# Two-directional chunked state scan on one core: other PSUM banks for the block inverse's increments and the solve, and the last chunk's state products placed behind the growths of each level

## Chip, cores and metric

One NeuronCore of one Trainium2 chip. The metric is the device time of one execution in microseconds, the median of several runs. Everything is float32.

## What is computed

A two-layer diffusion backbone over 256 latent and 256 context tokens. Each layer has a Fourier branch, latent attention, a bidirectional RWKV-7 time mixing, gates, a merge, and a grouped mixture of experts. The change concerns the time mixing alone:

```
def wkv_scan(r, w, k, v, a, b, S0, reverse):
    def step(S, inp):
        rt, wt, kt, vt, at, bt = inp
        sa = jnp.einsum('bhvk,bhk->bhv', S, at)
        S = S * wt[:, :, None, :] + sa[..., None] * bt[:, :, None, :] + vt[..., None] * kt[:, :, None, :]
        return S, jnp.einsum('bhvk,bhk->bhv', S, rt)
...
    for d in range(2):
        w = -jax.nn.softplus(-(w0[d] + jnp.tanh(xw) @ w_up[d])) - 0.5
        decay = jnp.exp(-jnp.exp(w)).reshape(B, T, H, N)
        ...
        s_fin, yd = wkv_scan(rh, decay, kd, vh, -kk, kk * a, S0[d], reverse=(d == 1))
...
y_ctx, s_ctx = rwkv_mix(pr_c, zero_state, *rw)
y_lat, _ = rwkv_mix(pr_l, s_ctx, *rw)
```

There are 8 heads of 64 channels. The context tokens go first and hand their final state to the latent tokens. In the last layer the context's outputs y are not needed, only its state.

## The kernel before

**Tiling of the scan.** The recurrence is worked in chunks of CH = 64 tokens. Context and latents have four chunks each, so a layer has STEPS = 8 steps k; step k works chunk k of direction 0 and the mirrored chunk of direction 1, called d = 0 and 1. Heads lie in pairs on the 128 partitions: j = 0 to 3 is the pair, h = 0, 1 the half. A tile of one direction is 128 x 256 (four pairs of 64 columns). `streams(l, k)` says whether step k has outputs: all steps but k < 4 of layer 1.

**A step in words.** DVE cumulates the logarithms of the decays along the chunk (`cumulate`, L1672 to L1681). ACT takes three exponentials: `growths` (L1280), `decays_before` (L1275) and `decays` (L1268). DVE multiplies keys with them (`operands`, L1692 to L1700). PE then makes `couple` (L768 to L775), the chunk's coupling matrix, and `grams(k, d)` (L789 to L801), the products with keys and, where there are outputs, with queries (the moving side is then 128 wide and not 64). The unit triangular coupling matrix is inverted blockwise. DVE's `begin` (L1702 to L1710) writes the masked coupling MT and the inverse X of blocks of 2. Then there are five levels n = 0 to 4. In each, POOL masks MT (`blocks`, L2013 to L2024), PE multiplies the mask with X (`join`, L878 to L884, into PSUM), ACT copies that to SBUF (L1357), PE multiplies again (`grow`, L886 to L893), and DVE adds the increment to X (L1732) and transposes X (L1734); the last level adds into the transposed inverse (L1737). Joins and growths are sixteen 64 x 64 by 64 x 32 products each, all recorded as L875.

**The last chunk's state products** run while the next chunk is inverted. `values` transposes the values (L786), ACT copies them (L1305), `correct_values` (L817) and `correct_state` (L827) accumulate the right-hand sides, ACT copies these (L1310), `solve` (L838) gives U, ACT copies U (L1316). `readout` is two groups, state against queries (L852) and values against scores (L854); `update` (L866) makes the state's increment, DVE adds it (L1752), ACT decays the state (L1333). `turns` (L808) transposes the keys, and ACT copies them (L1290). DVE's `masks` (L1712 to L1724) copies the grams with causal masks: L1719 for the queries, L1723 for the keys.

**PSUM.** `bank(d, n)` gives banks 0 to 3 to the grams, turned keys, readout and update, banks 4 and 5 (n = 2) to the couplings and, in the other half, the growths' increments, and banks 6 and 7 (n = 3) to the joins (half 0), the right-hand sides (half 0 too), and values and U (half 1). So `join` of level 0 waits until U is copied (L883).

**What sets the order.** Each engine has its program written out by hand and runs it in order; semaphores link them. PE's order is L895 to L917, ACT's L1336 to L1374, DVE's L1754 to L1782, POOL's L2043 to L2056. PE has per step: couple, correct_values, grams 0, correct_state, grams 1, solve, then level by level join 0, (turns in level 1, readout in level 2, update in level 3), join 1, grow 0, grow 1, and at the end values. SP loads weights ahead and has nothing to do with the scan.

## Time and profile before

| what | value |
|---|---|
| median of 3 runs | 2401.55 us (2401.13 to 2405.43) |
| the profiled execution's own time | 2416.39 us |
| its span, first to last instruction | 2414.7 us |
| mean granted clock of TensorE | 0.902 |
| PE busy | 2157.0 us, 89% |
| DVE, ACT, POOL busy | 696.7, 553.3, 269.6 us |
| scan of layer 0, first to last product on PE | 420.8 to 642.3 us |
| scan of layer 1, first to last product on PE | 1642.4 to 1884.6 us |

The profile is of one execution. A row of the timeline gives the start, the busy time from the first start to the last end, the engine, the line, and in brackets how long the engine stood idle before it and what released it. PE's products are pipelined, so two neighbouring rows overlap by some 0.07 us; the time of a group is best read from its start to the next one's. PEld are the weight loads. [...]

### The profile page before, as it was taken

Reading aid. Unit: us, or ns where it says so; the run is one execution under the profiler, and the core shown is the slowest. Engines: PE = TensorE matmul, PEld = TensorE weight load, DVE = VectorE, ACT = ScalarE, POOL = GpSimd, SP = SyncE. Lnnn points to the kernel's source line nnn. Section 1 sums busy time; section 2 is a strip of 40 time slices with the busy share of each in tenths; the row PEclk is TensorE's granted clock in tenths of the full one; section 3 lists DMA queues with packets and bytes.
Section 4 is the critical chain, followed back from the end, with each engine's and each line's share of the span. In section 5 each row is a group of like instructions: output and inputs, shape, how many; then the busy total and the mean of one; then the engine's idle time right before and its main releaser. Section 6 shows DMA issues by size and latency. Waiting matters only on the chain. (4 is left out here: it accounts for less than half of the span.)

```text
span 2414.7 us, 49410 instructions
## 1 busy us (share of the span) xinstructions
PE 2157.0 (89%) x21626; PEld 1387.5 (57%) x21626; DVE 696.7 (29%) x1672; ACT 553.3 (23%) x1292; POOL 269.6 (11%) x461
## 2 busy tenths in 40 slices
PE   6999898988899999999999599997999799987784
PEld 2454443888644444445556465557988688754452
DVE  1034345656331011311010214456455311300001
ACT  2123223444220001301111223324443301210001
POOL 0000000433100001101111200003233000011111
PEclk9999999788799999999999799995567899998997
DMA  6148634000121212539999611110000334799993
GB/s 279 70 179 336 255 126 157 3 3 3 54 87 57 100 52 105 223 114 386 400 391 394 246 49 41 55 48 2 3 3 3 140 133 181 257 350 396 401 408 131
DMA packets 55811, 399.64 MB, mean 166 GB/s; under 512 B 6672, under 2 KB 22928, under 8 KB 33648
## 3 DMA queue, kind: packets, MB, share of 16 engines
q1 hardware_dynamic: 43440, 361.94, 38.9%
q0 software_dynamic: 8576, 23.08, 2.5%
q10 hardware_dynamic: 3648, 12.45, 1.6%
q8 instruction: 117, 1.92, 0.3%
q14 instruction: 30, 0.25, 0.0%
HBM read 365.47 MB, written 31.98 MB: 165 GB/s over the span
## 5 line engine op out<-in xcount | busy, mean ns | idle before, releaser
L535 PE MATMUL ps<-H,memory 128*128 128x512 f32 (+2 forms) x1728 | 615.0, 512 | 7.4 <-DMA memory<-in_w_in 5.6
L535 PEld LDWEIGHTS ps<-H,memory 128*128 128x128 f32 (+1 forms) x1728 | 328.0, 191 | 282.6 <-issue 250.4
L1062 PE MATMUL ps<-memory 128*32 128x256 f32 x5120 | 299.9, 396 | 45.5 <-DMA memory<-in_eu 43.7
L535 PE MATMUL ps<-memory 128*128 128x512 f32 (+3 forms) x928 | 319.7, 495 | 6.5 <-issue 3.0
L1062 PEld LDWEIGHTS ps<-memory 128*32 128x32 f32 x5120 | 183.4, 114 | 158.6 <-issue 68.2
L535 PEld LDWEIGHTS ps<-memory 128*128 128x128 f32 (+1 forms) x928 | 173.3, 188 | 144.1 <-issue 127.2
L875 PE MATMUL ps<-memory 64*64 64x32 f32 x5120 | 231.0, 255 | 20.4 <-ACT memory L1316 19.2
L875 PEld LDWEIGHTS ps<-memory 64*64 64x64 f32 x5120 | 222.5, 177 | 28.2 <-issue 22.2
L1087 PE MATMUL ps<-memory 128*32 128x256 f32 x2560 | 144.8, 380 | 4.9 <-ACT memory L1454 3.8
L2024 POOL TENSOR_TENSOR memory<-memory,cons 128x256 f32<-128x256 f32 x160 | 115.2, 732 | 162.8 <-PE ps L875 95.4
L1087 PEld LDWEIGHTS ps<-memory 128*32 128x32 f32 x2560 | 79.9, 110 | 59.5 <-ACT memory L1454 10.0
L2089 POOL DMA_DIRECT2D expert_rows<-memory x128 | 69.6, 544 | 297.1 <-DVE memory L1957 276.2
L1390 ACT ACTIVATE memory<-ps 128x512 f32<-128x512 f32 (+1 forms) x48 | 23.6, 491 | 325.7 <-PE ps L535 325.7
L1357 ACT COPY memory<-ps 128x128 f32<-128x128 f32 x160 | 42.9, 268 | 185.9 <-PE ps L875 185.1
L1825 DVE TENSOR_TENSOR memory<-memory,ps 128x512 f32<-128x512 f32 (+1 forms) x32 | 17.7, 554 | 210.4 <-PE ps L535 210.4
L1732 DVE TENSOR_TENSOR memory<-memory,ps 128x128 f32<-128x128 f32 x128 | 35.6, 278 | 126.5 <-PE ps L875 124.0
L1734 DVE STREAM_TRANSPOSE memory<-memory 128x256 f32<-128x256 f32 x128 | 57.0, 445 | 4.4
L1952 DVE TENSOR_TENSOR memory<-memory,ps 128x256 f32<-128x256 f32 x16 | 6.7, 422 | 174.2 <-ACT memory L1452 174.2
L800 PE MATMUL ps<-memory 64*128 64x128 f32 (+1 forms) x512 | 56.3, 388 | 0.0
L1957 DVE COPY memory<-ps 128x256 f32<-128x256 f32 x32 | 13.6, 425 | 137.7 <-PE ps L1087 137.7
L556 PE MATMUL ps<-memory 128*32 128x512 f32 x384 | 47.3, 615 | 4.9 <-DMA memory<-in_w_ada 4.5
L800 PEld LDWEIGHTS ps<-memory 64*128 64x128 f32 x512 | 49.5, 286 | 3.1
(269 smaller groups left out, 2062.4 us busy)
## 6 DMA issues: line engine op xcount, KB each, us to landing
memory<-in_eg SPq DMA_DIRECT2D x32, 2048.0 KB, 16.4
memory<-in_eu SPq DMA_DIRECT2D x32, 2048.0 KB, 21.9
memory<-in_ed SPq DMA_DIRECT2D x32, 2048.0 KB, 22.8
memory<-in_w_ada SPq DMA_DIRECT2D x24, 2048.0 KB, 9.3
memory<-in_w_in SPq DMA_DIRECT2D x20, 2048.0 KB, 7.4
expert_rows<-memory SPq DMA_DIRECT2D x4, 3456.0 KB, 23.7
memory<-in_w_out SPq DMA_DIRECT2D x4, 2048.0 KB, 8.2
memory<-expert_rows ACTq DMA_DIRECT2D x19, 384.0 KB, 10.2
```

Of the source, the lines that this page charges most:

```text
L535: ins = mm(ps[0:M, bank, 0:w], lhs(k), rhs(k), start=(k == 0), stop=(k == n - 1))
L556: ins = mm(ps[32 * g:32 * g + 32, bank, :], CP[:, k, at:at + 32], slot(n, "ADA")[:, k * 512:k * 512 + 512], start=(n == first and k < 4), ...
L800: ins = mm(ps[:, bank(d, h), 128 * j:128 * j + CH * wide], BB[d][side(h), j], ER[p][d][side(h), 0:wide, j], start=True, stop=True)
L875: ins = mm(made[at, j], lhs[at, j], rhs[at, j], start=True, stop=True)
L1062: ins = mm(out_.rearrange("p (x n) -> p x n", x=2), XGT[:, k, g * GROUP:g * GROUP + GROUP], sets[b][:, 0:2, k * 512 + c * P:k * 512 + c * ...
L1087: ins = mm(ps[cc, 6 if last else 5, at:at + 256], HIDT[:, 0, g * P + k * GROUP:g * P + k * GROUP + GROUP], sets[b][:, 2, k * D + c * 256:k ...
L1357: act.copy(under(PS[n][d], n, d), under(part(d, 3, 0).rearrange("p (j n) -> p j n", n=CH), n, d))\
L1390: act.activation(SG[:, o % 2, 0:w], ps[:, 2 * (o % 2), 0:w], ACT.Sigmoid).then_inc(sem("merge_sigmoid"), 1)
L1732: tt(x, x, under(half(d, 2, 1 - p), n, d), ALU.add).then_inc(sem("inverse"), 1)
L1734: dve.transpose(flat(TWICE["XT"][p][d]), flat(ONCE["X"][d])).then_inc(sem("inverse"), 1)
L2024: tt(BTS[n][d], ONCE["MT"][d], over_pairs(con_(f"lev{LEVELS[n]}")), ALU.mult).then_inc(sem("blocks"), 1)
L2089: pool.dma_start(xg[bass.ds((2 * i + b) * tr, tr), c * 256:c * 256 + 256] .rearrange("(g t) n -> t g n", t=GROUP), YG[GROUP * c:GROUP * c ...
```

## The change

- The joins' banks get X's increments in their other half (`grow` writes part(d, 3, 1)); the right-hand sides go to part(d, 2, 1) and U to part(d, 2, 0), the couplings' bank, which now has the couplings in half 0 in every step. Values go to half 0 of the joins' banks and are made at the next step's start, behind `couple`.
- PE's order per step: grams 0, couple, values, grams 1; then each level has both joins and both growths, and behind the growths of level 0 correct_values, of level 1 correct_state, of level 2 solve and turns, of level 3 the readouts and update. `query` is the state part of the old readout, split off, so that it does not wait for U's copy.
- The logarithms of the decays lie by chunk in LW, so `cumulate` and POOL's `decays_before` read them there; ACT's copies `log_decays` are gone. `exps` counts six and not eight exponentials a step.
- GAK, the masked keys' products, gets two buffers, and the work area grows by 512 elements.
- ACT's order: values first; behind the joins of level 1 correct and growths; of level 2 solve; of level 3 turns, decays_before, diagonals, first_read, decays; at the end pick and decayed_state. DVE's order: masks(d) ahead of grow(0, d); cumulate behind grow(1, d); grown_keys behind grow(3, d), then decayed_keys and totals; reads and updates ahead of level 4. `operands` is split into grown_keys and decayed_keys. POOL's decays_before moves from level 1 to level 3.

The diff, cut to its core:

```diff
-        LW = [place(TOP + 2048 * (7 + d), 4) for d in range(2)]
+        LW = [work[:, TOP + 2048 * (7 + d):TOP + 2048 * (8 + d)].rearrange("p (c j n) -> p c j n", j=RJ, n=CH) for d in range(2)]
...
-        GAK = pairs(piece(2))
+        GAK = [pairs(piece(2)) for p in range(2)]
...
+                    if k >= 2:
+                        pe.wait_ge(sem("u_copied"), nth(N - 2, 1))
                     for j, d, h in problems:
-                        ins = mm(part(d, 2, p)[side(h ^ d), j], BB[d][side(h), j, d], ER[p][d][side(h), 0, j],
+                        ins = mm(part(d, 2, 0)[side(h ^ d), j], BB[d][side(h), j, d], ER[p][d][side(h), 0, j],
...
                     for d in both:
-                        pe.wait_ge(sem("joined_copied"), level(l * STEPS + k, len(LEVELS) - 1, d))
+                        pe.wait_ge(sem("inverse"), inverses(l * STEPS + k, 5, d))
...
+                    pe.wait_ge(sem("keys"), nth(N, d))
                     if k:
-                        pe.wait_ge(sem("state"), states(l, k - 1, d))
+                        pe.wait_ge(sem("turned"), carried(l, k - 1, d))
+                    if k >= 2:
+                        pe.wait_ge(sem("state_added"), carried(l, k - 2, d))
...
+                def query(k):
+                    N, p = l * STEPS + k, k % 2
+                    for d in both:
+                        if k + 1 < STEPS:
+                            pe.wait_ge(sem("masked"), nth(N + 1, d))
+                        if k + 2 < STEPS:
+                            pe.wait_ge(sem("turned"), carried(l, k + 1, d))
...
+                        pe.wait_ge(sem("state"), states(l, k, d))
+                    for j, d, h in problems:
+                        mm(part(d, 1, 0)[side(h), j], ONCE["S"][d][side(h), j], ER[p][d][side(h), 1, j], start=(j == 0), stop=False)
...
                     if n == 0 and k:
-                        pe.wait_ge(sem("u_copied"), nth(N - 1, 1))
+                        pe.wait_ge(sem("values_moved"), held(N - 1, 1))
...
                 for k in range(STEPS):
-                    more = k + 1 < STEPS
+                    grams(k, 0)
                     couple(k)
                     if k:
-                        correct_values(k - 1)
-                    grams(k, 0)
-                    if k:
-                        correct_state(k - 1)
+                        values(k - 1)
                     grams(k, 1)
-                    if k:
-                        solve(k - 1)
                     for n in range(len(LEVELS)):
-                        join(k, n, 0)
...
+                        for d in both:
+                            join(k, n, d)
+                        for d in both:
+                            grow(k, n, d)
+                        if k and n == 0:
+                            correct_values(k - 1)
+                        if k and n == 1:
+                            correct_state(k - 1)
+                        if k and n == 2:
+                            solve(k - 1)
+                        if n == 2 and k + 1 < STEPS:
                             for d in both:
                                 turns(k, d)
-                        if n == 2 and k and streams(l, k - 1):
-                            readout(k - 1)
-                        if n == 3 and k:
+                        if k and n == 3:
+                            if streams(l, k - 1):
+                                query(k - 1)
+                                readout(k - 1)
                             update(k - 1)
...
-                    for half, (out_, v) in enumerate(((LW[d][:, j, :], "w0"), (TS[:, u % 2, :], "a0"))):
+                    for half, (out_, v) in enumerate(((LW[d][:, :, j], "w0"), (TS[:, u % 2, :].rearrange("p (c n) -> p c n", n=CH), "a0"))):
...
+                    if k:
+                        values(k - 1)
                     for n in range(len(LEVELS)):
                         for d in range(2):
+                            join(k, n, d)
+                        if n == 1:
+                            if k:
+                                correct(k - 1)
+                            if more:
+                                for d in range(2):
+                                    growths(k + 1, d)
+                        if n == 2 and k:
+                            solve(k - 1)
+                        if n == 3:
+                            if more:
+                                for d in range(2):
+                                    turns(k, d)
+                                for d in range(2):
+                                    decays_before(k + 1, d)
+                                if k:
+                                    diagonals(k + 1)
...
+                            if more:
+                                for d in range(2):
+                                    decays(k + 1, d)
+                    pick(k)
                     if k:
                         for d in range(2):
                             decayed_state(k - 1, d)
...
                     for n in range(len(LEVELS)):
                         for d in range(2):
+                            if n == 0:
+                                masks(k, d)
+                            if n == 4 and k:
+                                if d == 0:
+                                    for e in range(2):
+                                        read(k - 1, e)
+                                    for e in range(2):
+                                        update(k - 1, e)
                             grow(k, n, d)
...
+                            if n == 1 and more:
+                                cumulate(k + 1, d)
+                            if n == 3 and more:
+                                grown_keys(k + 1, d)
+                        if n == 3 and more:
                             for d in range(2):
-                                if more:
-                                    totals(k + 1, d)
-                                if k:
-                                    update(k - 1, d)
+                                decayed_keys(k + 1, d)
+                            for d in range(2):
+                                totals(k + 1, d)
...
-                        if more and n == 1:
+                        if more and n == 3:
                             for d in range(2):
                                 decays_before(k + 1, d)
```

## Rows read from the trace of the kernel before

**Rows 1.** Windows of the scan: us, then each engine's busy time, granted clock.
```profile
444.17:629.80 185.63, 166.01 (x4178) 155.17 (x4176) 108.88 (x275) 81.91 (x249) 67.57 (x95) 0.82 0.01 3
1666.03:1758.79 92.76, 87.75 (x1610) 83.73 (x1608) 45.66 (x114) 36.66 (x111) 27.70 (x38) 0.50 0.01 3
1758.79:1786.43 27.64, 25.84 (x539) 24.47 (x537) 16.69 (x40) 12.22 (x37) 10.14 (x14) 0.62 0.01 2
1786.43:1872.26 85.83, 79.66 (x1778) 75.07 (x1777) 44.41 (x111) 32.15 (x97) 27.33 (x39) 0.70 0.01 3
```

**Rows 2.** Timeline, PE, step k=2 of layer 0: start, busy us, line, count.
```profile
476.43 1.16 PE L800 MATMUL ps<-memory 64*128 64x128 f32 x16
477.52 0.69 PE L838 MATMUL ps<-memory 64*64 64x64 f32 x32
479.58 2.81 PE L875 MATMUL ps<-memory 64*64 64x32 f32 x80 [1.36 <-ACT memory L1316]
482.33 0.71 PE L808 MATMUL ps<-cons,memory 64*128 64x64 f32 x16
...
485.06 1.15 PE L852 MATMUL ps<-memory 64*64 64x64 f32 x32
486.13 1.15 PE L854 MATMUL ps<-memory 128*64 128x64 f32 x32
```

**Rows 3.** Timeline, PE: waits before products, a tail, a context step of layer 1.
```profile
472.63 1.13 PE L817 MATMUL ps<-memory 64*64 64x64 f32 x32 [1.39 <-ACT memory L1305]
...
638.46 1.98 PE L852 MATMUL ps<-memory 64*64 64x64 f32 x32 [1.35 <-ACT memory L1316]
...
1698.39 1.13 PE L817 MATMUL ps<-memory 64*64 64x64 f32 x32 [0.31 <-ACT memory L1305]
...
1706.81 4.48 PE L875 MATMUL ps<-memory 64*64 64x32 f32 x80 [1.36 <-ACT memory L1316]
```

**Rows 4.** Windows, PE alone: us, busy us (products), granted clock, DMA.
```profile
476.00:496.40 20.40, 18.14 (x552) 1.00 0.01 4
612.50:615.80 3.30, 2.98 (x87) 1.00 0.02 5
616.00:622.60 6.60, 6.60 (x122) 0.50 0.01 2
622.80:632.80 10.00, 7.46 (x216) 1.00 0.01 3
1642.40:1762.80 120.40, 115.08 (x2094) 0.50 0.01 3
1797.00:1824.10 27.10, 26.79 (x486) 0.50 0.01 3
```

**Rows 5.** Lines, 470 to 495 us: count | busy us, mean ns | idle before.
```profile
L1706 DVE TENSOR_TENSOR memory<-ps,cons 128x256 f32<-128x256 f32 x2 | 0.8, 404 | 0.9 <-PE ps L775 0.9
...
L1719 DVE TENSOR_TENSOR memory<-ps,cons 128x512 f32<-128x512 f32 x2 | 1.4, 692 | 2.2 <-PE ps L800 2.2
...
L1732 DVE TENSOR_TENSOR memory<-memory,ps 128x128 f32<-128x128 f32 x8 | 2.1, 268 | 4.7 <-PE ps L875 4.7
...
L1734 DVE STREAM_TRANSPOSE memory<-memory 128x256 f32<-128x256 f32 x8 | 3.6, 445 | 0.3
...
L1678 DVE TENSOR_TENSOR_SCAN memory<-cons,memory 128x256 f32<-128x256 f32 x1 | 0.7, 691 | 0.3 <-ACT memory L1265 0.3
...
L1284 ACT ACTIVATE memory<-memory 128x256 f32<-128x256 f32 x2 | 0.8, 417 | 0.0
...
L1316 ACT COPY memory<-ps 64x512 f32<-64x512 f32 x2 | 1.2, 580 | 0.5 <-PE ps L838 0.5
...
L1290 ACT COPY memory<-ps 128x512 f32<-128x512 f32 x2 | 1.1, 598 | 0.0
...
L1357 ACT COPY memory<-ps 128x128 f32<-128x128 f32 x10 | 2.7, 270 | 7.1 <-PE ps L875 7.0
```

**Rows 6.** The line L1230: duration ns min/median/max, first and last start.
```profile
L1230 ACT ACTIVATE memory<-ps,vecs x32: 678/687/698, 367.2 to 1633.1; 128x512 f32<-128x512 f32 x32
```

More of the change, by code:

```diff
@@ L921, in _ @@
                 solve(STEPS - 1)
+                query(STEPS - 1)
                 readout(STEPS - 1)
@@ L1258, in _ @@
                 part = lambda d, n, x: ps[:, bank(d, n), 256 * x:256 * x + 256]
-                def log_decays(k):
-                    for d in range(2):
-                        if k >= 2:
-                            act.wait_ge(sem("rhs"), nth(l * STEPS + k - 2, d))
-                        act.copy(TWICE["E3"][k % 2][d], LW[d][:, :, columns(k, d)]).then_inc(sem("exps"), 1)
                 def decays(k, d):
@@ L1334, in decayed_state, with join @@
                     ins.then_inc(sem("state"), 1)
-                log_decays(0)
+                def join(k, n, d):
+                    act.wait_ge(sem("joined"), level(l * STEPS + k, n, d))
+                    act.copy(under(PS[n][d], n, d), under(part(d, 3, 0).rearrange("p (j n) -> p j n", n=CH), n, d))\
+                       .then_inc(sem("joined_copied"), 1)
                 for k in range(2):
                     diagonals(k)
-                for d in range(2):
-                    decays_before(0, d)
-                    growths(0, d)
-                for d in range(2):
-                    decays(0, d)
+                for act_on in (growths, decays_before, decays):
+                    for d in range(2):
+                        act_on(0, d)
                 for k in range(STEPS):
@@ L1346, in _ @@
                     if k:
-                        correct(k - 1)
-                    if more:
-                        log_decays(k + 1)
-                    if k:
-                        solve(k - 1)
-                        if more:
-                            diagonals(k + 1)
+                        values(k - 1)
                     for n in range(len(LEVELS)):
                         for d in range(2):
-                            act.wait_ge(sem("joined"), level(l * STEPS + k, n, d))
-                            act.copy(under(PS[n][d], n, d), under(part(d, 3, 0).rearrange("p (j n) -> p j n", n=CH), n, d))\
-                               .then_inc(sem("joined_copied"), 1)
-                        if more and n == 1:
-                            for d in range(2):
-                                turns(k, d)
-                        if more and n < 2:
-                            decays_before(k + 1, n)
-                            growths(k + 1, n)
-                        if more and n == 2:
-                            for d in range(2):
-                                decays(k + 1, d)
-                        if n == 2:
-                            pick(k)
-                        if n == 3 and k and first(k - 1) and streams(l, k - 1):
-                            for d in range(2):
-                                first_read(k - 1, d)
@@ new lines, in _ @@
+                            join(k, n, d)
[15 more added lines that the diff above has]
+                                    diagonals(k + 1)
+                            if k and first(k - 1) and streams(l, k - 1):
+                                for d in range(2):
+                                    first_read(k - 1, d)
+                            if more:
+                                for d in range(2):
+                                    decays(k + 1, d)
@@ L1731, in grow @@
                         x = under(ONCE["X"][d], n, d)
-                        tt(x, x, under(half(d, 2, 1 - p), n, d), ALU.add).then_inc(sem("inverse"), 1)
+                        tt(x, x, under(half(d, 3, 1), n, d), ALU.add).then_inc(sem("inverse"), 1)
                         dve.wait_ge(sem("inverse"), halved(N, n + 1, d))
@@ L1736, in grow @@
                         x = under(TWICE["XT"][p][d], n, 1 - d)
-                        tt(x, x, under(half(d, 2, p), n, 1 - d), ALU.add).then_inc(sem("inverse"), 1)
+                        tt(x, x, under(half(d, 3, 1), n, 1 - d), ALU.add).then_inc(sem("inverse"), 1)
                 def read(k, d):
@@ L1752, in update @@
                     tt(state, state, half(d, 0, 0), ALU.add).then_inc(sem("state_added"), 1)
-                for d in range(2):
-                    cumulate(0, d)
-                for d in range(2):
-                    operands(0, d)
-                for d in range(2):
-                    totals(0, d)
+                for made in (cumulate, grown_keys, decayed_keys, totals):
+                    for d in range(2):
+                        made(0, d)
                 for k in range(STEPS):
@@ L2051, in _ @@
                             blocks(k, n, d)
-                        if more and n == 1:
+                        if more and n == 3:
                             for d in range(2):
```

103 lines of the change are left out of this document (44 added, 59 removed).

## The prediction

> **What bounds the kernel now.** I read stretches of the scan with their granted clock first, then PE alone in order of time, then the other engines' durations. The profiled execution took 2416.39 us, the median of the plain runs is 2401.55. I work out a difference in the profiled execution and take it from the median. About 0.2% (4.8 us) is what a measurement of this kernel can tell from no change.
>
> The change touches only the scan: 16 steps, eight in each layer. PE bounds it. In the steps k=1 to 7 of layer 0 PE is busy 166.0 of 185.63 us, DVE 108.9, ACT 81.9, POOL 67.6 [rows 1]. Ten steps have a readout (these seven, and k=5 to 7 of layer 1): 185.63 + 85.83 = 271.5 us, both stretches from the start of `couple` to the start of the last `values`. The context steps k=1 to 3 of layer 1 take 92.76, k=4 there 27.64 [rows 1].
>
> Two things make them long. First, two waits in each step: PE stands 1.36 us before level 0 for ACT's copy of U (L1316), and 1.39 us before `correct_values` for ACT's copy of the values (L1305) [rows 2, 3]. At the low clock the second is only 0.31 [rows 3]. Second, the clock. [...]
>
> PE's own work in a readout step at 2.4 GHz, from start to start [rows 2]: the twenty blocks of 16 products (L875) 2.75/5 = 0.55 each, 11.0; `grams` 2 x 1.09; `turns` 0.64; state readout, value readout and update 1.07 + 1.09 + 1.08 (the last taken like the one before); `values` 0.3, half of `turns`; four products of 32 (`couple`, `correct_values`, `correct_state`, `solve`) of 0.6. Sum 19.8. With the two waits, 22.6. At 1.2 GHz a context step is 92.76/3 = 30.92; less 0.31 and 1.36 that is 29.25 of work, a block being 4.4/5 = 0.88 and a readout product 1.9 [rows 3]. A readout step would be 29.25 + 2 x 1.9 = some 33 there.
>
> **What is removed.** (1) The wait of level 0 for U's copy: X's increments get a bank half of their own, right-hand sides and U go into the couplings' bank, and `solve` stands behind level 2, so that level 3 hides its copy. (2) Most of the wait for the values' copy: `grams(k,1)`, 1.09, now lies under it. (3) ACT's `log_decays` copies, for which only the scan's start waited. (4) In the tail, `query` no longer waits for the last copy of U: its 1.9 us fill a wait of 1.35 [rows 3].
>
> **What is added.** I lay the new order out at full clock. c is the end of `couple`; I give 0.13 us from PE to a reader and 0.1 back. On DVE `begin` is three operations of 0.40, 1.2 a direction; one direction's `masks` is 2 x 0.69; `grow` is 0.27 + 0.45 less their overlap, 0.7 [rows 5].
> - Level 0: ACT's two value copies (0.58 each [rows 5]) end at c+1.75, so join(0,0) starts at 1.9 and not at 1.5; join(0,1) waits for DVE's second `begin`, to 2.6. Waits 0.54.
> - Level 1: DVE now does masks, grow, masks, grow in turn and has X ready for direction 1 at c+6.25. PE has `correct_values` and one join before it and is there at 5.4. Wait 0.95. (Before, both masks lay under PE's products.)
> - Level 2: ACT's new order is the copies of level 1, `correct`, both `growths(k+1)`, then the copies of level 2. The second growth waits for DVE's second `cumulate`, and DVE does grow, cumulate, grow, cumulate, 4 x 0.7 = 2.8, from the end of PE's grow(1,0). With growth 0.41, copy 0.27 [rows 5] and handovers the first copy of level 2 is there after 3.7. PE has grow(1,1), `correct_state` and two joins, 2.25. Behind the waiting growth on ACT stand the join copies, behind these PE. Waits 0.22 for DVE and 1.24 for ACT.
> - Level 3: `query` needs ACT's two copies of the turned keys (0.54 each), which stand behind this level's join copies: 0.5.
> - Level 4: DVE has grown_keys (2 x 0.8), decayed_keys, totals, reads and updates before its last growths. That backlog lies under the three readout products (3.24), and `grams(k+1,0)` covers the last inverse. 0 if the cover holds, 0.6 if not. I take 0.
> - POOL beside DVE's cumulate: from 0 to the 0.7 of one product more. I take 0; it is a source of error in level 2.
>
> A step at full clock: 19.8 + 0.54 + 0.95 + 1.46 + 0.5 = 23.3, against 22.6. So at a constant high clock the change would lose 0.7 a step. At a constant low clock it gains 1.6, because every chain above but some 0.1 is covered by blocks of 0.88.
>
> **The clock.** It falls during or soon behind idle. After the 1.39 us wait `correct_values` takes 1.13, twice its high-clock time [rows 2, 3]. It falls also in level work with little idle: 2.98 busy of 3.30 us at 1.00, and right behind 6.6 us at 0.50 [rows 4]. It comes back behind dense products, as in the two readouts that end this 0.50 stretch, and the level work behind them stays at 1.00 [rows 4]. In layer 1's context steps, level work and narrow grams, it never came back in 120 us. So I expect a fall in every readout step, since levels 1 and 2 are level work with 0.95 and 1.46 idle: some 6 to 9 us behind c. And I expect a rise within `query`, `readout` and `update`, which now stand together.
>
> The low stretch then holds the rest of a block, correct_state, eight blocks, solve, turns, two readout products and a third of update: at full clock 0.3 + 0.6 + 4.4 + 0.6 + 0.64 + 2.16 + 0.4 = 9.1, at half 15.1: +6.0. The waits in it shrink by 1.8. 23.3 + 6.0 - 1.8 = 27.5. With the fall placed at 6.0, 7.7, 8.5 and 9.3 I get 28.0, 26.9, 27.2, 27.5. I take 27.3; the mean of before is 27.15.
>
> [...]
>
> **The sum**, in us:
> - Ten readout steps: 273.0; less 1.7 twice, since no grams and couple follow a layer's last step; plus 0.5 twice, since the first enters at low clock: 270.6. Before, from couple's end: 271.5 - 2 x 1.06 = 269.4. So +1.2.
> - k=0: grams(1,0) now stands ahead of couple(1), 2.0 or 1.9 at half clock, and values(0), 0.6, behind it: +1.4 and +1.3. Three dense products from the start give layer 0 a longer stretch at high clock, -0.6. Together +2.1.
> - Context steps 1 to 3: 29.25 + 0.1 against 30.92, -4.9. The surest term.
> - k=4 of layer 1: wide grams round couple bring the clock up, level 1 loses it again: 26.6 against 27.64, -1.0.
> - Start: cumulate needs no log_decays, -0.3 in layer 0; in layer 1 the first grams also need no queries, -1.4. Together -1.7.
> - Tail: -1.4 in each layer, -2.8.
> - The gates write in pieces of 64, 0.69 each now [rows 6]. Between no change and a doubling; all but a layer's last few lie under PE's projections. I take 0, at worst +3.
> - No DMA, queue or load is moved.
> Sum: 1.2 + 2.1 - 4.9 - 1.0 - 1.7 - 2.8 = -7.1. In a profiled execution 2409.3, as a median 2394.5. Each us of error in the readout step is 10 us.
>
> **Rivals.**
> - The clock stays up in the readout steps. For: 20.4 us passed at 1.00 with a 1.36 us wait inside [rows 4]. Against: the new waits lie in level work, the thinnest there is. Then 23.3 a step, 40 us less: 2354. Chance 0.12.
> - Slower: the clock falls in level 1 and does not come back in the readouts, only in the next grams. Price: level 4 +1.3, the rest of update +0.5, grams +0.6, so 29.7 a step: 2418. For: from 1797.0 to 1824.1 three readout products with level blocks between did not raise it [rows 4]. Against: they now stand back to back. It decides once a step is over 28.5 (above 2406.4). Chance 0.18.
> - No difference: the waits removed are only handed on, a step of 27.6 to 28.5: 2397 to 2406. Chance 0.22.
> - My forecast, 2394.5, with 2372 to 2397 round it: 0.48.
>
> **Numbers.** Faster 0.60 (forecast and first rival), same 0.22, slower 0.18. The range 2368 to 2410 holds forecast, no difference and the near part of the slower case; the first rival and the far part of the slower one are left out.
>
> **What would show it.** Right: context steps of layer 1 at 29.3 us and 0.50; no wait of PE on U's copy before level 0; PE waiting on ACT's join copy in level 2, 1.2 us at high clock, and on DVE's growth in level 1, 0.9; low clock from level 1 to update in each readout step; a tail shorter by 1.4. Wrong: a clock of 1.00 right through level 2, a readout step under 26 or over 28.5, or PE waiting in level 4.

## The result, and the profile after

| | before | after |
|---|---|---|
| median of plain runs | 2401.34 us (4 runs) | 2378.53 us (4 runs, 2376.52 to 2380.68) |
| profiled execution, own time | 2416.39 us | 2376.52 us |
| mean granted clock | 0.902 | 0.922 |

The ratio is 0.9894, with a 95% interval of 0.987 to 0.9917: 22.8 us faster, where 7.1 was forecast. The profiled executions differ by 39.9 us. A second profile of the kernel before (below) shows why this is more than the medians' difference.

Windows of the scan after, in the columns of [rows 1]: layer 0 from the first `grams` of step 1 on, layer 1's context steps 1 to 3, its step 4, its steps 5 to 7; then a readout step that passed at high clock and the one behind it.

```profile
443.30:621.30 178.00, 155.83 (x4226) 147.50 (x4224) 107.53 (x277) 80.65 (x245) 67.38 (x96) 0.85 0.01 3
1654.57:1741.71 87.14, 85.65 (x1611) 82.75 (x1609) 42.64 (x114) 33.17 (x101) 26.82 (x38) 0.50 0.01 3
1741.71:1763.74 22.03, 18.47 (x538) 17.26 (x537) 14.80 (x41) 11.16 (x35) 9.37 (x14) 0.94 0.02 4
1763.74:1836.30 72.56, 61.80 (x1824) 58.32 (x1824) 43.75 (x113) 34.73 (x108) 27.56 (x40) 0.93 0.01 3
521.60:544.24 22.64, 19.23 (x605) 18.06 (x601) 15.94 (x42) 11.72 (x36) 9.95 (x14) 1.00 0.02 4
544.24:570.39 26.15, 23.39 (x601) 22.20 (x601) 15.84 (x42) 12.08 (x38) 9.95 (x14) 0.80 0.01 3
```

A context step is 87.14/3 = 29.05 us at 0.50, against 30.92. Readout steps come in two kinds. One with a clock of 1.00 throughout takes 22.4 to 22.6 us, one in which the clock falls 24.6 to 26.6. The mean of the eight that can be read from couple to couple is 25.1. The last step of a layer, k=7, takes 20.4 and 19.6 us from `couple` to the last `values`.

PE in order of time in the step at high clock. In brackets stands the wait before a group and what ended it:

```profile
525.15 2.44 PE L889 MATMUL ps<-memory 64*64 64x32 f32 x64 [0.42 <-ACT memory L1315]
527.38 0.71 PE L824 MATMUL ps<-memory 64*64 64x64 f32 x32
527.92 0.61 PE L889 MATMUL ps<-memory 64*64 64x32 f32 x16
529.40 1.61 PE L889 MATMUL ps<-memory 64*64 64x32 f32 x46 [0.88 <-POOL memory L2041]
...
532.24 0.66 PE L889 MATMUL ps<-memory 64*64 64x32 f32 x16 [0.24 <-DVE memory L1749]
533.99 1.06 PE L889 MATMUL ps<-memory 64*64 64x32 f32 x29 [1.09 <-ACT memory L1349]
...
538.85 1.15 PE L861 MATMUL ps<-memory 64*64 64x64 f32 x32 [0.52 <-ACT memory L1300]
539.92 1.15 PE L868 MATMUL ps<-memory 128*64 128x64 f32 x32
```

The reader sees the five new waits: 0.42 in level 0 for the value copies (L1315), 0.88 in level 1, 0.24 and 1.09 in level 2 for DVE's add and ACT's join copy (L1349), 0.52 before `query` for the turned keys (L1300). They sum to 3.15 us. The two waits of before sum to 2.75 at this clock [rows 2, 3]. The wait for U's copy is gone.

The clock of PE in stretches of the scan after, the columns of [rows 4]:

```profile
485.30:491.70 6.40, 6.40 (x118) 0.50 0.02 6
492.10:508.70 16.60, 13.84 (x437) 1.00 0.01 3
519.30:556.50 37.20, 31.16 (x970) 1.00 0.02 4
556.90:566.70 9.80, 9.80 (x192) 0.50 0.01 2
1744.70:1798.90 54.20, 44.60 (x1400) 1.00 0.01 4
1629.70:1744.20 114.50, 112.20 (x2042) 0.50 0.01 3
```

Falls come at about 457.7, 485.1, 508.9, 556.7 and 583.9 us in layer 0 and at 1799.1 in layer 1, all in or right behind level 2, and the clock is back 6.8 to 10.3 us later, within the readouts. Five of the eleven steps with wide grams (k=4 and 7 of layer 0, k=4, 5 and 7 of layer 1) have no fall at all. In k=7 the 1.09 us wait is not there, since no step follows whose growths ACT would have to make; the longest wait up to its readouts is 0.88 us. So of nine steps with that wait, six have a fall.

The tail of layer 0, solve of the last chunk to its readouts:

```profile
623.35 1.13 PE L845 MATMUL ps<-memory 64*64 64x64 f32 x32 [0.92 <-ACT memory L1320]
624.23 1.95 PE L861 MATMUL ps<-memory 64*64 64x64 f32 x32
626.11 1.97 PE L868 MATMUL ps<-memory 128*64 128x64 f32 x32
```

`query` (L861) follows solve at once; before, L852 stood 1.35 us [rows 3]. From solve's start to the end of the readouts it is 4.7 us, before it was 6.4.

### The profile page after: what moved, and what is told of

Its sections match the earlier page's. It is cut to its first block and busy times, and to the rows that moved or that the text cites. A ratio compares the mean times of both kernels' runs of the same rounds, so it can differ in the third digit from the quotient of the medians.

```text
span 2374.8 us, 49452 instructions
## 1 busy us (share of the span) xinstructions
PE 2111.4 (89%) x21626; PEld 1351.0 (57%) x21626; DVE 687.0 (29%) x1672; ACT 542.3 (23%) x1260; POOL 267.1 (11%) x461
## 5 line engine op out<-in xcount | busy, mean ns | idle before, releaser
L889 PE MATMUL ps<-memory 64*64 64x32 f32 x5120 | 222.8, 246 | 34.3 <-ACT memory L1349 14.1
L889 PEld LDWEIGHTS ps<-memory 64*64 64x64 f32 x5120 | 210.6, 167 | 44.8 <-POOL memory L2041 20.2
L2041 POOL TENSOR_TENSOR memory<-memory,cons 128x256 f32<-128x256 f32 x160 | 113.2, 729 | 112.6 <-DVE memory L1725 89.1
L1349 ACT COPY memory<-ps 128x128 f32<-128x128 f32 x160 | 41.2, 267 | 134.0 <-PE ps L889 133.5
L805 PE MATMUL ps<-memory 64*128 64x128 f32 (+1 forms) x512 | 46.5, 335 | 20.2 <-POOL memory L2059 10.8
L805 PEld LDWEIGHTS ps<-memory 64*128 64x128 f32 x512 | 41.2, 240 | 22.8 <-issue 21.9
```

What stands on the lines that cost most here:

```text
L805: ins = mm(ps[:, bank(d, h), 128 * j:128 * j + CH * wide], BB[d][side(h), j], ER[p][d][side(h), 0:wide, j], start=True, stop=True)
L889: ins = mm(made[at, j], lhs[at, j], rhs[at, j], start=True, stop=True)
L1349: act.copy(under(PS[n][d], n, d), under(part(d, 3, 0).rearrange("p (j n) -> p j n", n=CH), n, d))\
L2041: tt(BTS[n][d], ONCE["MT"][d], over_pairs(con_(f"lev{LEVELS[n]}")), ALU.mult).then_inc(sem("blocks"), 1)
```

## Experiments

There are twelve runs of ten kernels, each beside the kernel before on the same chip. Times are medians. Windows and rows come from one profiled execution of each run.

### Both kernels again

> The kernel before, unchanged, for a second profile. Its first profiled execution took 2416.39 us, 15 us over its plain runs. Theory (the clock's share in the scan varies from execution to execution): some stretch of the scan that stood at 0.50 in the first profile stands at 1.00 in this one, the span is 5 to 20 us shorter, and everything outside the scan is equal within 3 us. Rival (profiling itself costs about 15 us): span again 2412 to 2417 us with the same low stretches. Ratio of the plain runs 1.00 within 0.002.

> The changed kernel, unchanged. Both theories: 2376 to 2381 us, waits of PE in a readout step of 0.42, 0.88, 0.24, 1.1 and 0.52 us at 1.00 again. Theory (the clock): which steps pass without a fall differs from the first profile (there 5 of 11 steps from k=1 on with wide grams passed without a fall). Rival (the order fixes it): the same steps.

Measured: before 2408.43 (beside 2406.46), ratio 1.0026 (1.0 to 1.0051). Its profiled execution took 2401.53 us. After 2379.95, ratio 0.9896 (0.9837 to 0.9955). Windows of the second profile of the kernel before:

```profile
447.80:637.00 189.20, 164.70 (x4314) 153.35 (x4312) 108.92 (x276) 86.53 (x262) 67.36 (x95) 0.85 0.01 3
1665.00:1757.70 92.70, 87.70 (x1614) 83.70 (x1610) 45.61 (x114) 36.39 (x111) 27.61 (x38) 0.50 0.01 3
1757.80:1869.00 111.20, 94.99 (x2460) 88.06 (x2460) 60.20 (x152) 48.82 (x148) 37.35 (x53) 0.84 0.01 3
```

The same instructions took 24.4 to 31.2 us for a readout step (k=1 to 6 of layer 0, k=5 and 6 of layer 1) in one execution and 23.0 to 30.1 in the other. Step 4 of layer 1 took 27.64 us in the first profile and 23.06 in the second, step 5 31.19 and 24.37. First to last product, the two scans take 221.6 + 242.3 = 463.9 us in the first profile and 214.8 + 229.0 = 443.8 in the second, with 1000.0 and 1002.3 us between them. So the scans make more than the 15 us by which the first profile was over the median, and they differ by the clock, as expected. Outside them the second execution took 5 us longer, where 3 was the limit expected. After, the scans take 208.7 + 213.4 = 422.1. Against the second profile before that is 21.7 us less, near the medians' 22.8. The second profile of the changed kernel has 208.0 + 221.7 = 429.7, and with it the difference is 14.2: one pair of profiles doesn't settle it to some 8 us. In the second profile of the changed kernel the mean readout step is again 25.2 us, with falls in other steps (k=2 and 5 of layer 0 pass at 22.4, step 4 of layer 1 takes 26.6), so the order doesn't fix which step falls. Seven of the nine steps with the 1.09 us wait have a fall, and k=7 again has none.

### What the two old waits cost

```diff
                     couple(k)
                     if k:
+                        filler(ps[:, 0, 0:256], 2)
                         correct_values(k - 1)
...
                         solve(k - 1)
+                        for d in both:
+                            pe.wait_ge(sem("inverse"), halved(l * STEPS + k, 0, d))
+                        filler(ps[:, 4, 256 * (1 - k % 2):256 * (1 - k % 2) + 256], 3)
```

`filler` issues products of the 128x128 identity with a constant tile of 256 columns; nobody reads them.

> The kernel before, with idle PE time filled by products nobody reads: two of 128x128 by 128x256 behind couple and three behind solve in each step but the first, some 0.9 and 1.3 us at high clock, inside the two waits of 1.39 and 1.36 us. Nothing is removed, no wait is shortened. Theory (most of what the two waits cost is the clock that they take down): the clock stays at 1.00 in the readout steps of layer 0 and these take 22.6 to 23.5 us instead of 26.5 on average; layer 1's context steps may rise too. 2340 to 2375 us. Rival (the waits cost only their own length): the time stays at 2401 or rises, since the fillers take 0.85 us each at low clock where there is no idle time for them: 2400 to 2425 us.

Measured: 2369.59 us, ratio 0.9867 (0.9816 to 0.9918).

```profile
444.00:617.00 173.00, 164.62 (x4382) 148.71 (x4380) 107.93 (x276) 85.26 (x260) 67.24 (x95) 0.96 0.01 4
1665.00:1795.00 130.00, 126.28 (x2950) 114.08 (x2946) 80.46 (x204) 62.18 (x191) 48.49 (x66) 0.84 0.01 3
```

PE's busy share of the first window rose from 87% (164.70 of 189.20) to 95%, its clock from 0.85 to 0.96. At 1.00 a filler takes 0.44 us: 22 of them in a row, recorded as 44, took 9.76 in a later run, both_warm. At 0.50 it takes 1.0 and not 0.85: two took 2.0 in another, both_fill. The readout steps of layer 0 take 22.9 to 23.5 us, but for the first, 24.5. The old order with its two waits at full clock was 22.6 by the prediction, so the fillers keep the length of the waits and give the clock. The kernel that only fills its idle time, with every wait kept, is some 10 us faster than the changed one beside it (2369.59 against 2379.95). Part of that comes from layer 1, where context steps of 25.3 to 27.0 us ran at 0.76 to 0.82 instead of 0.50. The fillers there came in another place than in both_fill, in whose profile they raised nothing.

### One wait more

The kernel after, with PE standing behind `solve` for ACT's copy of U, which the change had made unnecessary:

```diff
                         if k and n == 2:
                             solve(k - 1)
+                        if k and n == 2:
+                            pe.wait_ge(sem("u_copied"), nth(l * STEPS + k - 1, 1))
```

> The changed kernel with one wait put back: PE waits behind solve, ahead of turns, until ACT has copied U of both directions, some 1.3 us idle in each of 14 steps, as the kernel before did ahead of level 0. Theory (a wait costs its length and what the clock loses by it): 14 x 1.3 = 18 us for the length, and the steps that passed at 1.00 now fall: 2400 to 2415 us. Rival (a wait costs its length alone): 2395 to 2398 us.

Measured: 2413.82 us, ratio 1.0041 (1.0013 to 1.0069). A window of layer 0's readout steps, then PE in order of time around the new wait:

```profile
455.00:634.00 179.00, 152.56 (x4022) 144.56 (x4020) 103.61 (x267) 75.80 (x231) 66.01 (x94) 0.81 0.01 3
...
491.16 1.06 PE L889 MATMUL ps<-memory 64*64 64x32 f32 x29 [1.09 <-ACT memory L1351]
...
494.25 1.12 PE L813 MATMUL ps<-cons,memory 64*128 64x64 f32 x16 [1.28 <-ACT memory L1328]
```

Fourteen waits of 1.28 are 18 us at most, the kernel lost 34 against the changed one. The rest, 16 us, is clock: all eleven steps with wide grams now have a fall, and a readout step takes 26.9 to 27.7. That is the step that I had forecast for the changed kernel, 27.3. How the new wait brings the fall is not shown in every step: in the one above the clock is down from 492.4, in `solve`, 0.6 us before that wait begins. In seven of the eleven it falls within the new wait or at most 1.2 us behind it, k=7 of both layers among them, which have no wait of 1.09.

### The clock alone

The kernel after, with two dense products in the longest wait. PE first waits for DVE's masks of direction 0, which read the bank that these products write; they were made in level 0, so nothing is waited for here:

```diff
                         for d in both:
                             join(k, n, d)
+                        if k and n == 2:
+                            pe.wait_ge(sem("masked"), nth(l * STEPS + k, 0))
+                            filler(ps[:, 0, 0:256], 2)
                         for d in both:
                             grow(k, n, d)
```

> The changed kernel with two products of 128x128 by 128x256 that nobody reads, 0.43 us each at high clock, inside PE's 1.1 us wait of level 2; no wait is shortened. Theory (that wait costs its own 1.1 us and, more, the clock): a readout step stays 22.4 us long, but the clock holds at 1.00, so the eleven steps lose the 2 to 4 us that a fall costs: 2350 to 2362 us, between the changed kernel's 2379 and the 2341.8 of the kernel with the growths moved, which also saves the 1.1 us. Rival (moving the growths won by shortening work or other waits): no gain, 2378 to 2390 us.

Measured: 2366.24 us, ratio 0.9841 (0.9802 to 0.988). PE around the filler (L793; the two products are recorded as four), and windows of layer 0's readout steps and layer 1's context steps:

```profile
477.85 0.66 PE L893 MATMUL ps<-memory 64*64 64x32 f32 x16 [0.24 <-DVE memory L1756]
478.44 1.13 PE L793 MATMUL ps<-cons 128*128 128x256 f32 x4
479.60 1.06 PE L893 MATMUL ps<-memory 64*64 64x32 f32 x29
```

```profile
447.70:604.00 156.30, 138.48 (x4164) 128.21 (x4161) 105.69 (x274) 80.06 (x245) 66.09 (x95) 1.00 0.01 4
1655.00:1740.00 85.00, 83.36 (x1592) 78.68 (x1591) 42.29 (x115) 33.10 (x102) 24.22 (x35) 0.55 0.01 3
```

The filler ends when the wait did, so it costs a readout step nothing, and no readout step has a fall: 22.4 to 22.6 us each where the mean was 25.1. Length and other waits are those of an unfilled step without a fall. This shows the 1.09 us wait in level 2 as what the falls of the changed kernel hang on. The profiled execution, 2359.01, lies in the expected 2350 to 2362, the median does not. The context steps cost it 4 us: there the wait is only 0.5 and the fillers add 1.45 us of work at 0.50 (30.49 us a step). The slowest plain run, 2372.86 us, has a mean granted clock of 0.923 against 0.930 in the profiled one; where it was lower no trace shows.

### Take the wait away: growths behind the join copies

The same wait can be removed instead of filled. On ACT, `growths(k+1)` waited for DVE's second `cumulate` ahead of level 2's join copies. Nobody needs these growths before the next step.

```diff
-                        if n == 1:
-                            if k:
-                                correct(k - 1)
+                        if n == 1 and k:
+                            correct(k - 1)
+                        if n == 2:
                             if more:
                                 for d in range(2):
                                     growths(k + 1, d)
-                        if n == 2 and k:
-                            solve(k - 1)
+                            if k:
+                                solve(k - 1)
```

> The changed kernel with one move on ACT: the exponentials growths(k+1) stand behind the join copies of level 2 and no longer ahead of them. Theory (PE's 1.1 us wait in level 2 comes from ACT's copy queued behind a growth that waits for DVE's cumulate, and it is the wait that takes the clock down): the wait before grow(2,0) falls under 0.2 us, the clock stays at 1.00 in nearly all readout steps, a readout step takes 21.5 us, against 22.6 to 26.2; eleven steps win 1 us for the wait and 2 to 4 us where the clock fell: 2345 to 2365 us. Rival (the level 1 wait of 0.88 us, or the sum of idle time in levels 0 and 1, is enough to take it down): the wait is gone but the clock still falls in most steps, 1 us a step won: 2365 to 2372 us.

Measured: 2341.79 us, ratio 0.9747 (0.9697 to 0.9797). Windows (readout steps of layer 0; context steps 1 to 3 of layer 1; the steps behind them), and PE's waits in a step:

```profile
449.00:594.00 145.00, 130.25 (x4120) 123.39 (x4118) 104.86 (x271) 76.65 (x235) 66.08 (x94) 1.00 0.02 4
1630.10:1715.20 85.10, 85.10 (x1612) 82.56 (x1610) 42.63 (x114) 33.48 (x101) 26.83 (x38) 0.50 0.01 3
1715.30:1798.00 82.70, 74.01 (x2302) 70.03 (x2304) 57.75 (x151) 42.10 (x131) 36.92 (x53) 0.98 0.02 4
```

```profile
504.26 1.15 PE L861 MATMUL ps<-memory 64*64 64x64 f32 x32 [0.52 <-ACT memory L1300]
...
513.15 2.39 PE L889 MATMUL ps<-memory 64*64 64x32 f32 x62 [0.42 <-ACT memory L1315]
...
517.42 1.61 PE L889 MATMUL ps<-memory 64*64 64x32 f32 x46 [0.88 <-POOL memory L2041]
...
520.25 1.61 PE L889 MATMUL ps<-memory 64*64 64x32 f32 x46 [0.24 <-DVE memory L1749]
```

The 1.09 is gone, and in this profile every fall with it: readout steps of 21.2 to 21.5 us at 1.00. It is 37 us under the changed kernel. By length, nine waits of 1.09, some 0.7 in each of three context steps (28.34 us, PE busy 85.10 of 85.10) and 0.9 in each k=0 make about 14; the other 23 us are clock, as in after_fill, where a readout step lost 2.7 without being shortened. The 0.88 us wait in level 1 stayed and took the clock down nowhere in this execution.

Run once more beside the last version:

> The kernel with the growths behind the join copies of level 2, once more, beside both_moves on one chip. Both theories: 2339 to 2345 us, readout steps at 1.00 of 21.2 us, context steps of the last layer at 0.50 of 28.3 us.

Measured: 2342.85 us, ratio 0.9748 (0.9719 to 0.9776). The time is as expected, the clock not quite. This profile has two falls in its eleven steps, one in `query` of k=6 of layer 0 (22.9 us) and one in k=7 of layer 1 (24.4 us to the last `values`, where it was 19.6). PE's rows, then its windows:

```profile
566.10 1.92 PE L861 MATMUL ps<-memory 64*64 64x64 f32 x32 [0.52 <-ACT memory L1300]
...
1788.03 3.02 PE L889 MATMUL ps<-memory 64*64 64x32 f32 x55 [0.96 <-issue]
```

```profile
566.30:569.50 3.20, 3.20 (x62) 0.50 0.00 0
1788.30:1798.30 10.00, 10.00 (x202) 0.50 0.01 3
```

The second comes behind waits of 0.88 and 0.96 us, the first in a step whose longest wait is the 0.88. So without the 1.09 falls are rare, none and two of eleven, where the changed kernel has six and seven; they are not ruled out.

### The wait in level 1: masks behind the first grow

```diff
-                            if n == 0:
-                                masks(k, d)
+                            if n == 0 and d == 0:
+                                masks(k, 0)
...
                             grow(k, n, d)
+                            if n == 0 and d == 1:
+                                masks(k, 1)
```

> The changed kernel with one move on DVE: masks(k,1) stands behind grow(k,0,1) and no longer ahead of it; the wait of level 2 for ACT stays. The profile names POOL's L2041 as what ended PE's 0.88 us wait in level 1. Theory (it is DVE's growth behind two masks): the wait goes under 0.15 us, some 10 us in eleven steps, 2365 to 2372 us, and the clock still falls at the 1.1 us wait of level 2. Rival (POOL's masks of the blocks end it): the wait stays at 0.88 us and the time within 3 us of the changed kernel's 2379.

Measured: 2365.26 us, ratio 0.9831 (0.9772 to 0.9889).

```profile
450.00:600.00 150.00, 135.58 (x3834) 128.44 (x3833) 99.99 (x258) 73.78 (x226) 65.08 (x92) 0.88 0.01 4
...
476.12 1.25 PE L889 MATMUL ps<-memory 64*64 64x32 f32 x33 [0.40 <-issue]
...
480.35 1.06 PE L889 MATMUL ps<-memory 64*64 64x32 f32 x29 [1.09 <-ACT memory L1349]
...
573.31 2.04 PE L889 MATMUL ps<-memory 64*64 64x32 f32 x62
...
576.55 0.79 PE L889 MATMUL ps<-memory 64*64 64x32 f32 x21 [0.33 <-issue]
```

DVE's order was the cause of the level-1 wait, as the theory had it, and the release named L2041 (POOL) was only the last of several signals. In k=2 of layer 0, shown first, 0.40 of it is left. In most other steps up to k=6 it is gone, as in k=6, shown last, where level 2 then waits 0.33. The 1.09 behind it stays, and so do the falls: six of eleven steps have one. The one inner step at 1.00 throughout takes 21.5 us where it took 22.4 to 22.6, one with a fall 25.7 for 26.1, so the move is worth 0.4 to 1 us a step, at most 9 in nine steps. The median is 14 us under the changed kernel. The rest can't be put down to fewer falls, since the changed kernel's two profiles have six and seven; it was not told apart from the difference between executions.

### Both moves

> Both moves together: growths behind the join copies of level 2 (2341.8 us alone) and masks(k,1) behind grow(k,0,1). Theory (DVE makes the level 1 wait): readout steps at 1.00 go from 21.2 to 20.4 us, 10 us in all: 2330 to 2336 us. Rival (POOL makes it): 2340 to 2345 us.

> Both moves once more. Its first profile had the clock come up in context step 2 of the last layer (steps 2 and 3: 24.2 and 18.6 us instead of 28.3); its plain runs lay between 2331 and 2341. Theory (that rise was where the clock's own timing fell and the second move is worth some 0.5 to 0.8 us in each of eleven steps): 5 to 9 us under growths_late beside it, 2333 to 2338 us, and context steps back at 28.3 us and 0.50 in this profile. Rival (the second move makes the rise likely): a rise in the context steps again and a median of 2325 us or less.

Measured: 2334.4 us (2317.93 to 2340.5), ratio 0.9715 (0.9656 to 0.9774); again, 2333.96, ratio 0.9694 (0.9659 to 0.973), 9 us under growths_late beside it. Readout steps take 20.4 to 21.4 us in the first profile, but for one of 22.7 with a fall at 542.9 us, and 20.6 to 21.2 in the second. Context steps of layer 1, in the first profile up to the clock's rise and behind it, then in the second:

```profile
1604.70:1669.10 64.40, 64.30 (x1215) 62.54 (x1212) 34.06 (x89) 21.96 (x67) 23.07 (x34) 0.50 0.01 3
1669.40:1778.00 108.60, 96.61 (x3056) 91.39 (x3055) 75.57 (x206) 62.89 (x193) 46.60 (x67) 1.00 0.02 4
```

```profile
1604.70:1715.00 110.30, 110.20 (x2044) 106.67 (x2046) 56.12 (x150) 40.57 (x124) 35.89 (x52) 0.50 0.01 3
```

This is the fastest version, 3.1% under the kernel before. In one execution the clock came up in the second context step and stayed (the next steps took 18.6 and 19.0 us in place of 28.34), in the other it stayed at 0.50 for 110 us with PE busy all but 0.1 of them. These two executions took 2317.93 and 2336.97 us. The ten runs lie between 2317.93 and 2345.46, with mean granted clocks of 0.941 and 0.925 at the ends; the plain ones have no trace, so how many had the rise is not known.

Two kernels tried to have this rise each time, both with the two moves: two fillers ahead of `grams(k,0)` in the last layer's context steps, and 22 fillers in the 10 us of idle ahead of each layer's scan.

```diff
                     if streams(l, k):
                         pe.wait_ge(sem("queries"), 2 * readouts(l, k) - 1 + d)
+                    if d == 0 and not streams(l, k):
+                        filler(ps[:, 0, 0:256], 2)
```

> Both moves, and in the four context steps of the last layer two products of 128x128 by 128x256 that nobody reads ahead of grams(k,0), 0.85 us each at low clock, 0.43 at high. Theory (these steps stand at 0.50 for want of dense work once the clock has fallen, not for a wait): the clock comes up in one of them and stays for the rest, three steps go from 28.4 to 21 to 24 us: 2308 to 2325 us. Rival (it takes more than that, or it falls again in the thin level work): the context steps stay near 0.50 and take 1.7 us more each, 6 us over both_moves.

```diff
                 for u in range(6, 2 * RJ):
                     lora_up(u)
+                pe.wait_ge(sem("rin_copied"), RT * (l + 1))
+                for _ in range(22):
+                    mm(ps[:, 0, 0:256], ident, con_("reset", RJ * CH), start=False, stop=False, skip_group_check=True)
                 handover("pe", pe)
```

> Both moves, and 22 products of 128x128 by 128x256 that nobody reads ahead of the scan, in the 10 us in which PE waits for the first keys. Theory (step 0 and the context steps of the last layer stand at 0.50 because PE comes into the scan from 10 us of idle, and their narrow products never bring it back reliably; at 1.00 they would hold it): scan of layer 1 begins at 1.00, steps 0 to 3 take 18.5 to 20 us instead of 24 to 28, about 30 us less: 2300 to 2312 us. Rival (the short waits of step 0, 0.2 to 0.6 us in level work, take it down at once): step 0 is back at 0.50 within 7 us, and the time stays at 2330 to 2338 us.

Measured: 2346.15 us, ratio 0.9731 (0.9657 to 0.9805), and 2343.78 us, ratio 0.9743 (0.9705 to 0.978). The context steps of the first, then start and context steps of layer 1 in the second:

```profile
1603.00:1715.00 112.00, 111.90 (x1967) 105.97 (x1968) 54.51 (x144) 37.58 (x113) 34.43 (x50) 0.50 0.01 3
```

```profile
1589.00:1610.00 21.00, 19.63 (x196) 14.57 (x196) 15.26 (x32) 9.70 (x21) 5.89 (x9) 1.00 0.01 2
1610.30:1715.70 105.40, 105.31 (x1946) 101.78 (x1945) 54.39 (x148) 41.19 (x124) 33.64 (x50) 0.50 0.01 3
```

Neither brings the rise each time. In the profile, two fillers cost 2.0 us a step (1.0 each at 0.50, where 0.85 was expected) and raised nothing; it is of an execution of 2352.18 us, and one plain run took 2327.57 at a mean granted clock of 0.942, so a rise may have come there as in both_moves (0.941). Warmed up, layer 1 starts at 1.00 (PE busy 19.63 of 21.00), as the theory had it, but falls at 1610.1 us, 6 us into step 0, as the rival had it, and then stays at 0.50 with PE busy 105.31 of 105.40. Its median is above the rival's 2330 to 2338, which stays unexplained. What would hold the clock up in the context steps stays open.

## Why the prediction was right or wrong

The direction was right, the size was not: 2378.5 lies in the range, 16 us under the point.

**The step that failed**: "So I expect a fall in every readout step, since levels 1 and 2 are level work with 0.95 and 1.46 idle: some 6 to 9 us behind c", and with it the term of the sum that took 27.3 us for each of ten readout steps. Three things in it were wrong. The 0.88 us wait of level 1 does not by itself take the clock down as a rule (growths_late keeps it in every step; one of its profiles has no fall, the other two). The 1.09 us of level 2 takes it down in some steps only, at 10.7 to 12.4 us behind `couple`'s end in the first profile, and a stretch at 0.50 is 6.8 to 10.3 us long and not 15.1 (17.0 once, in the second). And the last step of each layer does not have that wait at all: I gave it a fall like the others, 27.3 - 1.7 = 25.6 us, and it took 20.4 and 19.6. The mean of the other eight is 25.1. I had read from [rows 4] that a wait of 1.36 was sometimes survived, and still gave each step a fall. With six of ten steps at my 27.3 and four at my 23.3 the mean would have been 25.7.

**What it made of the sum.** From `couple` to the last `values`, the ten readout steps took 271.5 us in the first profile before, 256.3 in the second and 240.9 after. My term was +1.2. Against the first profile it is -30.6, against the second -15.3. The second is the fairer base, as the first execution lay 15 us over its median; with it the whole change of the scans is 21.7 us, near the medians' 22.8. So this one term is as large as the miss of 16 us. The other terms' errors only happen to cancel: step 0 was 3.6 us too low, tails, context steps and step 4 of layer 1 together 3.4 too high. Of its 15.3, the eight inner steps have only 3.5 (mean 25.1 against 25.5) and the two last steps 11.8.

**The other terms.** At full clock a step takes 22.4 to 22.6, 23.3 was forecast: a block takes 0.52 us and not 0.55 (0.6 of the 0.7), the rest is the waits. These came nearly one by one: level 0 0.42 (0.54 forecast), level 1 0.88 (0.95) on DVE, level 2 0.24 on DVE (0.22) and 1.09 on ACT behind the growths (1.24), level 3 0.52 (0.5), level 4 none. The context step is 29.05 (29.35), the surest term and right. Step 0 was off: from the scan's first product to the next `couple` it is 2.5 and 3.1 us longer and not 2.1 in both together; 0.9 us of each is the same wait for ACT in level 2, which growths_late took away and my layout did not have there. Step 4 of layer 1 took 21.1 in one profile and 26.6 in the other (26.6 forecast), as the clock had it. The tail is 1.6 shorter from `solve` on (1.4 forecast), 2.2 to 2.5 from the last `values` on. The idle ahead of the scan's first product went from 10.60 to 9.22 in layer 1, -1.4 as forecast, and from 10.47 to 10.44 in layer 0, where I had -0.3.

Two values were given in the prediction without a row. The handovers, 0.13 us from PE to a reader and 0.1 back: in the profile before, ACT's copy of the right-hand sides starts at 476.55, 0.12 behind the end of `correct_state` (476.43 in [rows 2]), and PE starts 0.15 and 0.14 behind ACT's copies of the values (done at 472.48, PE at 472.63) and of U (479.44, 479.58). And POOL beside DVE's cumulate, taken as 0 with 0.7 at worst: in the profile after, the second `cumulate` of a readout step, beside which POOL's `decays_before` still runs for 0.2 us, takes 0.78 where the first takes 0.65. In context steps 1 to 3 of layer 1 it is 1.23.

No run shows a frequency. The 2.4 and 1.2 GHz of the prediction stand for the granted clocks of 1.00 and 0.50, at which its rows were read: [rows 2] up to the readouts lie in 20.4 us at 1.00 [rows 4], the context steps are 92.76 us at 0.50 [rows 1].

**The rivals.** "The clock stays up" was half true: five of eleven steps with wide grams have no fall. "Slower" needed the clock to stay low past the readouts: it was back within them each time in the readout steps, where three readout products now stand back to back. "No difference" had the right length of waits (3.15 for 2.75 at full clock) and the wrong worth of them. What the first turned on is which waits the clock falls behind. By the profiles it falls behind 1.09 us in six and seven of nine steps, in every step once 1.28 is added (u_wait), in none once the 1.09 is filled (after_fill), in none or two of eleven once it is removed (growths_late, growths_late_again).

**Not tried.** The change's parts on PE's side (the banks, `solve` behind level 2, `grams` in the values' wait) were not undone one by one, as they share their buffers; u_wait alone puts one removed wait back. What each part is worth is known from the traces only.

## What to carry to other kernels

Price a wait of TensorE by its length and by the clock behind it: here 1.09 us in the thin level work cost 3.7 us a readout step (25.1 against 21.4), while with the 0.88 us ahead of it alone a fall was rare (none and two of eleven steps). Look at the last step of a loop by itself, since waits that come from the next step's work are not there. When an engine's order is written out by hand, look for an instruction that waits for something nobody needs yet, with copies behind it that TensorE waits for: moving it behind them (growths_late) gave 37 us, the whole change 22.8. And take two profiles before working out a difference of a few us, when the clock is not the same in each step.

## What was not expected of the hardware

- The executions of one program that were profiled here differ mainly through the clock: the kernel before took 2401.53 and 2416.39 us profiled (scans 443.8 and 463.9), and both_moves 2317.93 and 2336.97, with the rise of the clock in one stretch or not.
- Work without idle need not bring the clock back: 110 us of small products, PE busy 110.20 of 110.30, ran at 0.50, and so did 105 us of it behind a warm start at 1.00. In another execution of both_moves it came back at 1669 us there, with PE busy 64.30 of the 64.40 us before.
- Two products of 128x128 by 256 columns in a wait of 1.1 us kept 1.00 in all readout steps of the profile (after_fill). The same two raised nothing in the profile's context steps at 0.50 (both_fill).
